# Gate and up projections as seven half-size products per pair, and normed tiles transposed by DMA

## The diff under test

The merge gates (8 pairs of column blocks, for each of the gates a and b) and the feed-forward gate and up of column blocks 4 to 43 (20 pairs each) are made by Strassen's scheme. A pair is a product of a 2x2 block matrix of weights (two column blocks x two halves of the 16 feature blocks) with a 2x2 block matrix of activations (feature halves x token halves). `seven` issues seven products of 8 matmuls instead of eight. VectorE makes five sums of weight blocks for each pair and five sums of activation blocks once for a stage (two of them in place); ScalarE copies M4, M5 and M1 out of PSUM, where M2, M3 and M7 then go on in the same banks; GpSimd makes M4 - M5 and adds M1; VectorE makes the four output blocks. The weights in HBM are packed in pairs; the ring holds three pairs. The first four column blocks of the feed-forward stay as they were.

Own tiles, `post1` and `post2` are transposed by a DMA of the SyncE queue in one instruction for a tile of 128x2048 bf16, and VectorE then multiplies the gains in place. Some buffers, the order of loads on both queues and the time of the stores of `x1s` move with it. Cut to its core:

```diff
+    in_ring = [RING_LO + 24576 + 2048 * j for j in range(6)]
+    gates = stage("g", hT, (60160, 62208, 64256, 66304), in_ring, 0, (75008, 177408, 185600))
+    up = stage("u", hT2, (177408, 179456, 181504, 183552), in_ring[4:] + [210176] + in_ring[:4], 3, (161024, 169216, 198912))
...
-            src = xnp[PREFIX_TILES[n]] if n < 8 else xno[n % 2]
+            src = xnp[PREFIX_TILES[n]]
...
+        def product(st, n, name, out, lhs, rhs, start):
+            group(out[:, :], [(lhs[:, k, :], rhs[:, k, :]) for k in range(8)], st.tag, n, name, start=start, stop=True, again=not start)
+
+        def seven(st, n):
+
+            t = st.tag
+            (a11, _), (_, a22) = weight_blocks(st, n)
+            (b11, _), (_, b22) = st.blocks
+            ws = [slot_of(st, n, m) for m in range(5)]
+            bk = fill(every, (t, n, "b"), comb, t, n, "r2")
+            w.wait_ge(*loaded(load_of(st, n)))
+            w.wait_ge(hsum, t, "21-11")
+            product(st, n, "M4", bk, a22, st.hs["21-11"], True)
+            bk = fill(every, (t, n, "c"), comb, t, n, "r1")
+            w.wait_ge(wsum, t, n, 0)
+            product(st, n, "M5", bk, ws[0], b22, True)
+            bk = fill(every, (t, n, "a"), comb, t, n, "C11")
+            w.wait_ge(wsum, t, n, 1)
+            product(st, n, "M1", bk, ws[1], st.hs["11+22"], True)
+            w.wait_ge(prod, t, n, "M4")
+            w.wait_ge(wsum, t, n, 2)
+            product(st, n, "M2", bank(t, n, "b"), ws[2], b11, False)
+            w.wait_ge(prod, t, n, "M5")
+            w.wait_ge(hsum, t, "12-22")
+            product(st, n, "M3", bank(t, n, "c"), a11, st.hs["12-22"], False)
+            w.wait_ge(prod, t, n, "M1")
+            w.wait_ge(wsum, t, n, 3)
+            product(st, n, "M7", bank(t, n, "a"), ws[3], st.hs["21+22"], False)
+            bk = fill(every, (t, n, "d"), comb, t, n, "C22")
+            w.wait_ge(wsum, t, n, 4)
+            product(st, n, "M6", bk, ws[4], st.hs["11+12"], True)
...
+        for gp in range(8):
+            seven(gates, 2 * gp)
+            seven(gates, 2 * gp + 1)
+            wt = weights(("y", gp)).rearrange("p (y c k m) -> p y c k m", y=2, c=2, k=8)
+            w.wait_ge(*loaded(("y", gp)))
+            for j in range(4):
+                n, ts = gp * 4 + j, halves(j % 2)
                 bk = fill(every, ("ya", n), gmul, "a", n)
                 w.wait_ge(uav, 15)
-                group(bk[:, :], [(wa[:, k, :], ua[:, k, ts]) for k in range(8)], "ya", n)
+                group(bk[:, :], [(wt[:, 0, j // 2, k, :], ua[:, k, ts]) for k in range(8)], "ya", n)
                 bk = fill(every, ("yb", n), gmul, "b", n)
                 for t in range(16):
                     w.wait_ge(ubTe, t)
-                group(bk[:, :], [(wbo[:, k, :], ubT[:, k, ts]) for k in range(8)], "yb", n)
+                group(bk[:, :], [(wt[:, 1, j // 2, k, :], ubT[:, k, ts]) for k in range(8)], "yb", n)
...
-        def post_flip(stage, turn, i, xn_s):
-            for half in range(2):
-                bk = fill(turn, (stage, i, half), pev, stage, i, half)
-                w.wait_ge(pn, stage, "lo", i)
-                w.wait_ge(phi, stage, i)
-                flip(bk, [xn_s[i % 2][:, (half * 8 + j) * 128:(half * 8 + j + 1) * 128] for j in range(8)], stage, i, half)
-
-
-        pace = {"n": 0}
-
-        def mix_step():
-            what, j = MIX_PACE[pace["n"]]
-            pace["n"] += 1
-            if what == "two" and j >= 2:
-                post_flip("post1", every, j - 2, xn1)
...
-        for fc in range(4, 44):
-            ff_up(fc, 0)
-            ff_up(fc, 1)
-            if 11 <= fc < 27 and fc % 2 == 1:
-                i = (fc - 11) // 2
+        for n in range(PAIRS):
+            seven(up, n)
...
+        def copy_out(st, n, name, key, out):
+            w.wait_ge(mm, st.tag, n, name)
+            a.activation(out=out, in_=bank(st.tag, n, key)[:, :], func=AF.Copy).then_inc(prod.sem, prod.up(st.tag, n, name))
...
+        for n in range(PAIRS):
+            if n >= 2:
+                w.wait_ge(comb, "u", n - 2, "C11")
+            copy_out(up, n, "M4", "b", up.p4[n % 2])
+            if n % 2 == 1:
+                w.wait_ge(comb, "u", n - 1, "C22")
+                gate(n - 1, "22", up.p1)
+            if n >= 1:
+                free_of(n - 1, "11")
+            copy_out(up, n, "M5", "c", up.p5)
+            if n >= 1:
+                free_of(n - 1, "22")
+            copy_out(up, n, "M1", "a", up.p1)
+            if n % 2 == 0:
+                w.wait_ge(mm, "u", n, "M2")
+                gate(n, "21", bank("u", n, "b")[:, :])
+                w.wait_ge(mm, "u", n, "M3")
+                gate(n, "12", bank("u", n, "c")[:, :])
+                w.wait_ge(comb, "u", n, "C11")
+                gate(n, "11", up.p5)
...
+        def gains_in(gi, out, fl, *key):
+
+            v.tensor_tensor(out=out, in0=out, in1=gcol[:, gi, :].unsqueeze(2).to_broadcast([128, 16, 128]), op=ALU.mult).then_inc(fl.sem, fl.up(*key))
...
+        def weight_sum(st, n, m):
+
+            (a11, a12), (a21, a22) = weight_blocks(st, n)
+            x, y, op = [(a11, a12, ALU.add), (a11, a22, ALU.add), (a21, a22, ALU.add), (a12, a22, ALU.subtract), (a21, a11, ALU.subtract)][m]
+            older = 5 * n + m - len(st.slots)
+            w.wait_ge(*loaded(load_of(st, n)))
+            if older >= 0:
+                w.wait_ge(mm, st.tag, older // 5, WSUMS[older % 5])
+                w.wait_ge(wsum, st.tag, older // 5, older % 5)
+            elif st.tag == "u" and 5 * n + m >= st.at:
+                w.wait_ge(mm, "fu", 3, 1)
+            v.tensor_tensor(out=slot_of(st, n, m), in0=x, in1=y, op=op).then_inc(wsum.sem, wsum.up(st.tag, n, m))
+
+        def half_sum(st, name):
+
+            x, y = [st.blocks[int(b[0]) - 1][int(b[1]) - 1] for b in (name[:2], name[3:])]
+            v.tensor_tensor(out=st.hs[name], in0=x, in1=y, op=ALU.add if name[2] == "+" else ALU.subtract).then_inc(hsum.sem, hsum.up(st.tag, name))
...
+        def rest(st, n):
+
+            w.wait_ge(pdif, st.tag, n, "q")
+            v.tensor_tensor(out=st.p1, in0=bank(st.tag, n, "c")[:, :], in1=st.p1, op=ALU.add).then_inc(comb.sem, comb.up(st.tag, n, "r1"))
+            w.wait_ge(comb, st.tag, n, "r1")
+            v.tensor_tensor(out=st.p1, in0=st.p1, in1=bank(st.tag, n, "b")[:, :], op=ALU.subtract).then_inc(comb.sem, comb.up(st.tag, n, "r2"))
+
+        def block_11(st, n):
+            w.wait_ge(mm, st.tag, n, "M7")
+            v.tensor_tensor(out=st.p5, in0=bank(st.tag, n, "a")[:, :], in1=st.p4[n % 2], op=ALU.add).then_inc(comb.sem, comb.up(st.tag, n, "C11"))
+
+        def block_22(st, n):
+            w.wait_ge(mm, st.tag, n, "M6")
+            w.wait_ge(comb, st.tag, n, "r2")
+            v.tensor_tensor(out=st.p1, in0=bank(st.tag, n, "d")[:, :], in1=st.p1, op=ALU.add).then_inc(comb.sem, comb.up(st.tag, n, "C22"))
...
-                for half in range(2):
-                    w.wait_ge(mm, stage, i, half)
-                    norm_evict(bank(stage, i, half), half, gi, out(i), pev, stage, i, half)
+                w.wait_ge(turned[i % 2], stage, i)
+                gains_in(gi, out(i), pev, stage, i)
...
+        for i in range(8):
+            w.wait_ge(pev, "post1", i)
+            w.wait_ge(padd, "post1", i)
+        ff_mul(0, 0, 1)
+        half_sum(up, "11+22")
+        ff_mul(1, 1, 1)
+        half_sum(up, "21+22")
+        w.wait_ge(mm, "fu", 3, 0)
+        w.wait_ge(hsum, "u", "21+22")
+        half_sum(up, "21-11")
+        ff_mul(0, 2, 1)
+        half_sum(up, "11+12")
+        for m in range(3):
+            weight_sum(up, 0, m)
+        ff_mul(1, 3, 1)
+        w.wait_ge(hsum, "u", "11+12")
+        half_sum(up, "12-22")
+        for m in (3, 4):
+            weight_sum(up, 0, m)
...
+        def hidden(n, c, src):
+
+            fc, t = chunk_of(n)[0] + int(c[0]) - 1, int(c[1]) - 1
+            w.wait_ge(sil, n - 1, c)
+            if fc < 36:
+                w.wait_ge(spilled[(fc - 4) // 4], 0)
+            v.tensor_tensor(out=hid[:, fc, halves(t)], in0=src, in1=sq4[c], op=ALU.mult).then_inc(hide.sem, hide.up(fc, t))
+
+        def ahead(n, m):
+            if n + 1 < PAIRS:
+                weight_sum(up, n + 1, m)
+
+        w.wait_ge(phi, "post1", 7)
+        for n in range(PAIRS):
+            fc, is_gate = chunk_of(n)
+            if n % 2 == 1 and 3 <= n // 2 < 11:
+                i = n // 2 - 3
                 w.wait_ge(ld_p[i % 2], i)
                 if i >= 2:
                     w.wait_ge(mm, "pe", i - 2)
                 v.tensor_copy(out=pbf[i % 2], in_=pst[i % 2]).then_inc(pcast.sem, pcast.up(i))
+            for m in range(3):
+                ahead(n, m)
+            if not is_gate:
+                w.wait_ge(mm, "u", n, "M2")
+                hidden(n, "21", bank("u", n, "b")[:, :])
+            ahead(n, 3)
+            w.wait_ge(mm, "u", n, "M3")
+            if is_gate:
+                w.wait_ge(sil, n, "12")
+            else:
```

(147 more changed lines are left out.)

168 lines of the change are left out of this document (111 added, 57 removed).

## What the kernel has to compute

```python
D_MODEL = 2048; D_FF = 5632; MIX_A = MIX_B = 1024
h = rms_norm(x, g_pre_mix)
(a_x, a_b, a_c, q, k, v, og, a_lr, gate_a, gate_b) = split(h @ w_in)     # gate_a, gate_b: 2048 columns each
y_a = short_conv_branch(a_x, a_b, a_c, conv_w, w_a_out)
y_b = gla_branch(q, k, v, og, a_lr, ..., w_b_out)                        # chunked linear attention
mix = sigmoid(gate_a) * y_a + sigmoid(gate_b) * y_b
x = x + rms_norm(mix @ w_mix_out, g_post_mix)
h = rms_norm(x, g_pre_ffn)
f = (silu(h @ w_ff_gate) * (h @ w_ff_up)) @ w_ff_down
x = x + rms_norm(f, g_post_ffn)
h = rms_norm(x, g_pre_ple)
e = sigmoid(h @ w_ple_gate) * (p @ w_ple_proj)
x = x + rms_norm(e, g_post_ple)
```

## The kernel as it stood

| | |
|---|---|
| median of 3 runs (lowest to highest) | 2063.9 us (2063.51 to 2065.07) |
| the profiled execution's own time | 2063.99 us |
| its span (slowest core; all: 2051.7 to 2062.1) | 2062.1 us |
| TensorE matmuls busy | 1990.4 us, 97%, 10064 instructions |
| VectorE busy | 576.6 us, 28% |
| ScalarE busy | 479.2 us, 23% |
| GpSimd busy | 155.8 us, 8% |
| DMA, mean | 94 GB/s, 194.20 MB |
| TensorE in the chain that ended last | 89% |
| mean granted TensorE clock | 0.989 |

### One profiled run, no edit

The page is one execution under the profiler, slowest core; times in us unless marked ns, Lnnn a source line. Parts: engine busy times, 40 slices in busy tenths (PEclk is TensorE's granted clock), DMA queues, the critical chain, the costliest instruction groups (busy, mean ns, idle before and its releaser), DMA issues.

```text
span 2062.1 us, 25793 instructions; the slowest of 8 cores (2051.7 to 2062.1 us)
## 1 busy us (share of the span) xinstructions
PE 1990.4 (97%) x10064; PEld 942.3 (46%) x10064; DVE 576.6 (28%) x910; ACT 479.2 (23%) x990; POOL 155.8 (8%) x185
## 2 busy tenths in 40 slices
PE   5999999999999999999899999999999999998896
PEld 4644555444444444444344444444444444444442
DVE  5746666332222222226210111110100011006416
ACT  4734553100111111126300010100000011005655
POOL 0011111000000000000000000000000000000233
PEclk9999999999999999999999999999999999999998
DMA  9820404745545452849554444443444344365353
GB/s 240 219 45 1 69 14 62 119 66 76 78 71 82 71 84 39 172 68 250 137 89 79 87 80 95 82 82 68 75 82 73 68 90 81 70 145 128 72 93 163
DMA packets 49794, 194.20 MB, mean 94 GB/s; under 512 B 3307, under 2 KB 4715, under 8 KB 43660
## 3 DMA queue, kind: packets, MB, share of 16 engines
q0 software_dynamic: 38688, 137.44, 40.2%
q1 hardware_dynamic: 10988, 55.13, 8.1%
HBM read 313.20 MB, written 16.78 MB: 160 GB/s over the span
## 4 chain that ended last, share of the span: by engine, by line
PE 89%; DMA 6%; DVE 1%; ACT 1%; issue 1%; DVEq 0%; SPq 0%; ACTq 0%; POOL 0%; POOLq 0%
PE bank L326 88%; DMA arena<-w_mix 2%; DMA arena<-w_ffu 2%; PE bank L332 1%; DMA arena<-x 1%; DMA arena<-w_ple 1%; DMA arena<-xp 1%; DVE arena L916 1%; DVE arena L1202 0%; DVE arena L1109 0%; ACT arena L650 0%; ACT arena L778 0%; ACT arena L858 0%; ACT arena L856 0%; ACT arena L860 0%
## 5 line engine op out<-in xcount | busy, mean ns | idle before, releaser
L326 PE MATMUL bank<-arena 128*128 128x512 bf16 (+3 forms) x9344 | 1956.8, 371 | 31.4 <-DVE arena L916 10.9
L326 PEld LDWEIGHTS bank<-arena 128*128 128x128 bf16 (+1 forms) x9344 | 895.9, 99 | 1059.4 <-issue 66.1
L1137 DVE TENSOR_TENSOR arena<-bank,arena 128x512 bf16<-128x512 f32 x88 | 60.9, 692 | 546.8 <-PE bank L326 497.1
L809 ACT ACTIVATE arena<-bank 128x512 f32<-128x512 f32 x88 | 52.5, 597 | 508.4 <-PE bank L326 508.4
L764 ACT ACTIVATE arena<-bank 128x512 bf16<-128x512 f32 x64 | 38.1, 595 | 346.8 <-DVE arena L1164 263.2
L1090 DVE TENSOR_TENSOR arena<-bank,arena 128x512 f32<-128x512 f32 x64 | 44.3, 692 | 263.7 <-PE bank L326 263.7
L758 ACT ACTIVATE arena<-bank 128x512 f32<-128x512 f32 x64 | 38.2, 597 | 285.7 <-PE bank L326 285.7
L1164 DVE TENSOR_TENSOR arena<-bank,arena 128x512 f32<-128x512 f32 x32 | 22.1, 691 | 252.2 <-PE bank L326 252.0
L916 DVE TENSOR_TENSOR arena<-bank,arena 128x1024 bf16<-128x1024 bf16 x64 | 74.9, 1216 | 12.8 <-PE bank L332 12.7
L1348 POOL DMA_DIRECT2D arena<-w_ffu x44 | 31.4, 713 | 608.0 <-PE bank L326 426.7
L332 PE MATMUL bank<-arena 128*128 128x128 bf16 x656 | 50.0, 226 | 22.9 <-DVE arena L944 19.2
(11 more groups left out here) (104 smaller groups left out, 676.7 us busy)
## 6 DMA issues: line engine op xcount, KB each, us to landing
arena<-w_ffu POOLq DMA_DIRECT2D x44, 1024.0 KB, 8.2
arena<-w_gate POOLq DMA_DIRECT2D x16, 1536.0 KB, 13.9
arena<-w_fd POOLq DMA_DIRECT2D x16, 1408.0 KB, 10.3
arena<-x SPq DMA_DIRECT2D x16, 1024.0 KB, 11.6
arena<-w_conv POOLq DMA_DIRECT2D x8, 1536.0 KB, 14.5
arena<-xp SPq DMA_DIRECT2D x8, 1024.0 KB, 16.4
arena<-w_mix POOLq DMA_DIRECT2D x4, 2048.0 KB, 17.4
x1s<-arena SPq DMA_DIRECT2D x8, 1024.0 KB, 11.8
```

What stands on the lines that cost most here:

```text
L326: ins = pe.matmul(out, lhsT=l, rhs=r, start=(start and j == 0), stop=(stop and j == len(pairs) - 1))
L809: a.activation(out=sg[n % 2], in_=bank("fg", fc, half)[:, :], func=AF.Silu).then_inc(sil.sem, sil.up(fc, half))
L1137: v.tensor_tensor(out=hid[:, fc, halves(half)], in0=bank("fu", fc, half)[:, :], in1=sg[n % 2], op=ALU.mult).then_inc(hide.sem, hide.up(fc, ...
```

## Expected

The prediction took TensorE, busy 97% of the span, to bound the kernel: 2064 - 117 (matmuls and transposes removed) + 42 (transpose waits) - 7 (weight waits) = 1982 us, lowered to 1976 us for partly hidden waits, range 1946 to 2022 us.

## On the chip

Run time went down by 1.3%.

| | median us | lowest to highest | ratio to the kernel before (95% interval) |
|---|---|---|---|
| before, 4 runs | 2064.32 | 2063.51 to 2065.07 | |
| changed, 4 runs | 2037.89 | 2028.76 to 2041.83 | 0.9866 (0.9832 to 0.9899) |

The change makes the kernel 1.3% faster, 26 us, where 88 were forecast. Medians are of all runs of a kernel; the ratios leave single disturbed runs out.

A forecast was written before the change was run, and what follows sets the result against it.

The forecast's parts named there:

- 448 matmuls fewer save 96 us, and weights loaded earlier some 7 more: Merge-gate and feed-forward pairs on TensorE: 56 matmuls instead of 64 save 96 us; earlier loads may remove 7 us of waits.
- VectorE, ScalarE and GpSimd keep up with a pair: Inside the pairs: TensorE takes 12.0 us, VectorE 8.9 or 11.6 us, others have room; next to no stall expected.
- 24 tiles of transposes off TensorE save 21 us: Own tiles, `post1` and `post2`: moving their transposes to DMA was to remove 21 us of TensorE work.
- The sum: The prediction's total: 2064 - 117 + 42 - 7 = 1982 us, then lowered to 1976 us.
- A tile's transpose takes 6 to 10 us because it stands behind loads of its own queue, a step hides 3.5, and all tiles together cost 42 us: Where tiles are transposed: waits behind 1 MB residual loads, charged 20 us at `post1`, 10 at own tiles, 12 at `post2`.
- charged 32 us less 14 us saved, 18 net: `post1` and `post2`: the prediction charged DMA transpose waits of 20 us and 12 us there.
- charged 10 us less 7 saved, 3 net: Own tiles: the prediction charged 10 us of waits for their DMA transposes.
- The strongest way to the other side, a transpose slow by itself: DMA transposes move two-byte elements slowly, each of 24 tiles exposes 7 us or more, kernel near 2115 us; slower had chance 0.05.

## Looking back

### Why the prediction was wrong

The main cause of the measured outcome: the products save what they should, and the DMA transposes give three quarters of it back. With all 24 tiles transposed by TensorE and everything else of the change kept, the kernel took 1949.15 us, ratio 0.9456; the full change took 2037.89 us, ratio 0.9866. So the pairs and their load order are worth 112 us, and the DMA transposes cost 85 us net (the difference of the ratios, 0.0410, times 2064). The largest part of that, 39 us, goes when the weight loads beside the transposes are cut to almost nothing.

- **448 matmuls fewer save 96 us, and weights loaded earlier some 7 more: right, a little low.** 103 forecast, 112 measured. Busy time fell from 1990.4 to 1885.1 us with the transposes left on TensorE, and the idle time by 9 us; TensorE's waits for feed-forward and mixer weights (6.5 and 4.7 us before) are gone, and the idle time around the mixer's end (13.5 us between 860 and 1000 us before) shrank to 2.3 us, with the clock at 0.99 in place of 0.94.
- **VectorE, ScalarE and GpSimd keep up with a pair: right.** TensorE has no gap in 440 us of pairs. A weight sum of 1024 elements took 0.71 us, not the bound of 1.22 us, and a GpSimd pass 1.28 us.
- **24 tiles of transposes off TensorE save 21 us: right as work, lost as time.** TensorE's busy time is the same with its transposes (1885.1 us) and without them (1887.8 us), since around the new holes the granted clock fell to 0.83 to 0.86. Of the two levels, 1.2 and 2.4 GHz, TensorE ran part of its work behind the holes at the lower one: behind a wait of 21.5 us 18 matmuls took 5.8 us at a granted clock of 0.70, where 18 at full clock take 3.9 us. The sum had no term for the clock; it is about 24 us (2.7 us more busy time although 21 us of work are gone).
- **A tile's transpose takes 6 to 10 us because it stands behind loads of its own queue, a step hides 3.5, and all tiles together cost 42 us: this is the step that failed.** They cost 106 us (85 net and the 21 saved). The loads of the own queue were not what counted most after the mixer and the feed-forward; the weight loads of the GpSimd queue, which the sum did not have, were. Of the 24 tiles 13 landed in 4.4 us or less, so less than forecast, but the one beside two weight loads took 18.6 us and the one beside four took 37.4 us. With those weight loads cut they took 4.9 and 8.7 us, and the kernel fell by 39 us, while cutting the residual loads of the own queue brought 15 us and split the 37.4 us into 13.3 and 15.8 at two tiles. The DMA engines share their time between the two queues by packet and not by byte: in ten us of the long landing 506 packets of weights, 1.65 MB, went beside 507 of the transposes' queue, 0.13 MB. A transpose has 2,080 packets of 256 bytes; with weight packets of a quarter of the size the 37.4 us became 18.2. The kernel was then only 11 us faster, as the next tile took 15.0 us. The Trainium skill states this rule, page "DMA: Bandwidth & Descriptors", section "Queues, rings and completion order": each engine goes round the queues that have work, and drains one packet from a queue before it turns to the next. This case's counts, 506 against 507 and, with the smaller packets, 1,228 against 1,258 in 8 us, agree; in ten us at the start of the long landing it was 549 against 1,058, so not every stretch is even.
- **By stage.** `post1` and `post2` were charged 32 us less 14 us saved, 18 net; they cost 61 us (ratio 0.9866 against 0.9571 with only the own tiles by DMA). The 39 us of the weight queue are nearly all of the miss there, and the 22 left are near the charge. The own tiles were charged 10 us less 7 saved, 3 net; they cost 24 us, as with the own tiles alone by DMA the kernel took 1976.92 us. They landed in 4.3 to 17.0 us, 9.0 on average, which is the 6 to 10 us of the forecast; what was too small there is the cost of such a landing. Two in-order engines stand at one transpose: ScalarE for the buffer and VectorE for the tile, 12.4 and 12.6 us at the first one, and the attention's keys are behind them. That is read from the trace, and no run tests it.
- **The strongest way to the other side, a transpose slow by itself: did not happen.** One beside nothing else lands in 4.3 to 4.4 us. The Trainium skill, page "Advanced Engine Details and Errata", section "X-Bar Transpose (TRN2)", says that transposing DMAs are as fast as regular ones. The traces agree only in part: alone, a transpose ran at 193 to 236 GB/s by the slices of its stretch, a residual load alone at 276 to 294 GB/s.

What stays open: what the kernel takes with the weight loads and the residual loads beside the transposes both cut. It is also open how much of the own tiles' 24 us is the load of 1 MB ahead on the same queue, and how much the mere latency of 4.4 us for engines that work in order. The change's ratio has an interval of 7 us to each side, and the other kernels were timed beside other runs of the kernel before, so the shares above are good to some 7 us.

### What to carry to other kernels

In these traces a DMA of thousands of small packets paid for each of them up to one large packet of the other busy queue. Such a DMA is priced by the packets that both have on an engine and by the neighbour's packet time (here 0.29 to 0.37 us), and not by its bytes. Work taken off the bounding engine has to save more than the waits that it brings to the engines that work in order behind it: here 21 us of TensorE work were traded for 85 us more idle time, and the lower clock behind the waits took the 21 us back. Seven products for eight was worth its full share of matmuls here, where a 56-matmul pair (12 us) left the other engines the time for their sums.

### What the runs showed of the hardware that was not expected

- A DMA transpose of 128x2048 bf16 is some 2,080 packets of 256 bytes; alone it lands in 4.3 to 4.4 us, behind a residual load and beside 4.5 MB of weight loads in 37.4 us, and beside weight packets of a quarter of the size in 18.2 us.
- Its issue holds the queue: the SyncE queue was busy for 1.5 to 16 us with issuing one, where a plain load took 0.3 to 1.3 us, so that what is behind it in the program is issued late too.
- A sum of two bf16 tiles of 128x1024 in SBUF took 0.71 us on VectorE, the eviction of as many elements from PSUM with the gains 1.22 us.
- The clock was granted at 0.50, so 1.2 GHz, in stretches in which TensorE had been idle, such as 959 to 964 us, in a wait of 27.8 us. When TensorE worked again, it was 0.76 from 979 to 984 us (19 matmuls in 5 us) and 1.00 from 984 to 989 us (25):

```profile
959.00:964.00 5.00, 0.00 (x0) 0.00 (x0) 1.91 (x5) 3.28 (x8) 0.00 (x0) 0.50 0.60 111
...
979.00:984.00 5.00, 5.00 (x19) 2.06 (x18) 0.00 (x0) 1.61 (x2) 0.00 (x0) 0.76 0.55 105
```
